# Feed-forward gate by seven block products for eight, down product in chunks of four feature tiles between those jobs

**Profiler page.** The page is one execution under the profiler, slowest core; times in us unless marked ns, Lnnn a source line. Parts: engine busy times, 40 slices in busy tenths (PEclk is TensorE's granted clock), DMA queues, the critical chain, the costliest instruction groups (busy, mean ns, idle before and its releaser), DMA issues.

```text
span 3562.4 us, 50566 instructions
## 1 busy us (share of the span) xinstructions
PE 3527.7 (99%) x21758; PEld 2893.4 (81%) x21758; DVE 1806.2 (51%) x2434; ACT 1266.4 (36%) x1919; POOL 338.7 (10%) x323
## 2 busy tenths in 40 slices
PE   8999999999999999999999999999999999999998
PEld 8887888877788887888887888888887777888887
DVE  5445434455543445544344544434767767665444
ACT  5434322344432233332234433223533333543222
POOL 2011101100110111110010211002000000010000
PEclk9999999999999999999999999999999999999999
DMA  7213332321333233332322223233323222533232
GB/s 234 77 57 96 96 95 92 98 72 58 102 95 95 93 97 91 102 98 83 108 90 84 61 80 101 89 101 95 93 89 89 72 66 75 184 110 107 89 101 77
DMA packets 325569, 337.65 MB, mean 95 GB/s; under 512 B 12256, under 2 KB 306402, under 8 KB 325090
## 3 DMA queue, kind: packets, MB, share of 16 engines
q1 hardware_dynamic: 325058, 334.33, 30.5%
q10 hardware_dynamic: 288, 0.09, 0.0%
HBM read 319.69 MB, written 14.68 MB: 94 GB/s over the span
## 4 chain that ended last, share of the span: by engine, by line
PE 94%; DVE 4%; ACT 1%; issue 0%; POOL 0%; ACTq 0%; DVEq 0%; POOLq 0%
PE P L97 92%; PE P L100 2%; DVE lo L118 1%; DVE sP L148 0%; DVE sA L118 0%; DVE rw_S L118 0%; POOL sP L161 0%; DVE x L118 0%; ACTq L165 0%; DVE ds L126 0%; DVE rw_S L126 0%; DVE rw_k L126 0%; POOL sA L161 0%; DVE rw_kk L118 0%; DVE rw_dc L138 0%
## 5 line engine op out<-in xcount | busy, mean ns | idle before, releaser
L97 PE MATMUL P<-aH,lo 128*128 128x512 f32 x2840 | 1131.8, 399 | 3.1 <-DVE q L126 1.4
L97 PE MATMUL P<-aH,hi 128*128 128x512 f32 x2840 | 1106.9, 390 | 0.0
L97 PE MATMUL P<-aL,hi 128*128 128x512 f32 x2840 | 1106.3, 390 | 0.0
L111 ACT ACTIVATE hi<-raw 128x1024 fp32r<-128x1024 f32 (+2 forms) x607 | 610.2, 1006 | 1054.8 <-PE P L97 1050.7
L118 DVE TENSOR_TENSOR lo<-raw,hi 128x1024 fp32r<-128x1024 f32 (+2 forms) x607 | 748.2, 1249 | 246.9 <-ACT hi L111 246.8
L97 PEld LDWEIGHTS P<-aH,lo 128*128 128x128 f32 x2840 | 533.2, 188 | 130.8 <-issue 16.2
L97 PEld LDWEIGHTS P<-aH,hi 128*128 128x128 f32 x2840 | 533.0, 188 | 113.0
L97 PEld LDWEIGHTS P<-aL,hi 128*128 128x128 f32 x2840 | 533.6, 188 | 110.8 <-issue 5.3
L97 PE MATMUL P<-bH,lo 128*128 128x512 f32 x832 | 324.8, 390 | 0.0
L97 PE MATMUL P<-bH,hi 128*128 128x512 f32 x832 | 323.7, 389 | 0.0
L97 PE MATMUL P<-bL,hi 128*128 128x512 f32 x832 | 323.7, 389 | 0.0
(11 more groups left out here) (316 smaller groups left out, 4063.3 us busy)
## 6 DMA issues: line engine op xcount, KB each, us to landing
raw<-in_w_ffn_in_dram SPq DMA_DIRECT2D x176, 512.0 KB, 3.6
raw<-in_w_in_dram SPq DMA_DIRECT2D x163, 512.0 KB, 3.8
raw<-in_w_ffn_out_dram SPq DMA_DIRECT2D x96, 384.0 KB, 3.0
raw<-in_w_ffn_dram SPq DMA_DIRECT2D x62, 512.0 KB, 3.8
raw<-in_w_o_dram SPq DMA_DIRECT2D x26, 512.0 KB, 3.5
raw<-in_w_mem_kv_dram SPq DMA_DIRECT2D x16, 512.0 KB, 5.9
raw<-in_w_ffn_out_dram SPq DMA_DIRECT2D x16, 512.0 KB, 3.4
held_dram<-hold SPq DMA_DIRECT2D x24, 256.0 KB, 2.2
```

The source lines that it names most:

```text
L97: return self.e.matmul(out, l, r, start=start, stop=stop, skip_group_check=skip) if self.e else Nothing()
L111: return self.e.activation(out, in_, func, scale=scale)
```

**Old kernel.**

| | us |
|---|---|
| median of 3 runs (3561.81 to 3565.52) | 3563.68 |
| profiled execution, first to last instruction | 3562.4 |
| TensorE busy in it | 3527.7 (99%) |
| VectorE busy | 1806.2 (51%) |
| ScalarE busy | 1266.4 (36%) |
| GpSimd busy | 338.7 (10%) |

**Task.**

```python
def _swiglu(x, w_in, w_out):
    gu = x @ w_in
    return (jax.nn.silu(gu[..., :D_FF]) * gu[..., D_FF:]) @ w_out
...
        x = x + _swiglu(_rmsnorm(x, g_ffn[i]), w_ffn_in[i], w_ffn_out[i])
```

**Modification.** Every gate job from gate 4 on (9 of 11 in each of the four layers) makes its two output tiles from block products. The weights of the job are cut in 2 x 2 blocks (even and odd contraction tiles; first and second 128 columns), the activations as well (even and odd tiles; first and second 256 tokens). A product over a block has four j, each a pair of contraction tiles, and 256 columns of tokens, so 4 x 3 matmuls; eight such products are the job as it was. Now seven are made (`FORMS`), four of them from sums of weight blocks (S1 to S4, `combine` on VectorE) and four from sums of activation blocks (T1 to T4). Products that enter more than one result stay in PSUM as partial sums, and ScalarE copies four intermediate values out (`snap`); VectorE adds those to the two banks (`s_sum`).

- The sums of activations are made once per layer: `t_in` (ScalarE, two tiles times gain), `t_sum` (VectorE, four differences of 256 columns), `t_high` (ScalarE, 1024), `t_low` (VectorE, 1024), for four j. They are put into the list behind the norm, between the steps of gate 2 and up 2 and behind them.
- The weights of a seven-product job are four units of hi and lo, in this order: A11 A12, S1 S2, A22 (512 elements), S3 S4. They come from a pair of neighbouring raw buffers, both freed at the fourth split.
- The down product takes chunks of 4, 4, 4, 4 and 6 feature tiles. Each of the first four is cut in four units of two output tiles, and a unit stands behind each of the gate and up jobs that follow the chunk. Its weights have a buffer of their own, raw_side, in the place of the keys and values of the memory attention (kv), which are reloaded for the next layer at its norm. bH and bL shrink to 12 tiles.
- Layer 1's norm comes after 8 steps, as in the other layers. The constants of the scan are loaded again before the first pair of heads of the second model, since kept2 lies over them.

```diff
+CHUNKS = [(0, 4), (4, 4), (8, 4), (12, 4), (16, 6)]
+SEVEN = ("ffn_gate",)
+
+
+def ffn_steps(l):
+
+    jobs = ffn_jobs(l, ("w_ffn_in", l), ("w_ffn_out", l), CHUNKS, FF, "ffn_gate", "ffn_up", "x", 2 * l + 1, 2 * l + 2 if l + 1 < DEPTH else 9)
+    ups = {j.arg: j for j in jobs if j.post == "ffn_up"}
+    gates = {j.arg: j for j in jobs if j.post == "ffn_gate"}
+    downs = {f0: j for (f0, n), j in zip(CHUNKS, [j for j in jobs if j.name[0] == "down"])}
+    first = abreast([gates[0], ups[0]]) + jobs_steps([gates[2], ups[2]])
+    main = first[:8] + [Step("norm", 2 * l + 1, pe=2.5, lat=4.0), Step("fetch_side", l)] + first[8:]
+    for j in range(4 if SEVEN else 0):
+        for i, name in enumerate(("t_in", "t_sum", "t_high", "t_low")):
+            main.insert(22 + 9 * j + 2 * i, Step(name, 2 * l + 1, j))
+    before = 0
+    for f0, n in CHUNKS[1:]:
+        side = job_steps(downs[before])
+        for s in side:
+            s.side = True
+        units, at = [side[i:i + len(side) // 4] for i in range(0, len(side), len(side) // 4)], 0
+        for c in range(f0, f0 + n, 2):
+            for job in (gates[c], ups[c]):
+                main += seven_steps(job) if job.post in SEVEN else job_steps(job)
+                if at < 4:
+                    main += units[at]
+                    at += 1
+        before = f0
+    return main + job_steps(downs[before])
...
+FORMS = (("A11", 0, 0, "X", ("B", 0, 0)), ("S1", 1, 0, "Y", ("T", 0)), ("A22", 2, None, "Z2", ("T", 3)), ("A12", 0, 1, "Z1", ("B", 1, 0)),
+         ("S2", 1, 1, "X", ("T", 1)), ("S4", 3, 1, "Y", ("B", 1, 1)), ("S3", 3, 0, "X", ("T", 2)))
+SNAPS = {0: "m1", 1: "m5", 2: "z2", 4: "u2"}
+
+
+def seven_steps(job):
+
+    return [Step("smm", job, i, j, j + 2, pe=0.72) for i in range(len(FORMS)) for j in (0, 2)]
...
-        jobs = ffn_jobs(l, ("w_ffn_in", l), ("w_ffn_out", l), [(0, 12), (12, 10)], FF, "ffn_gate", "ffn_up", "x", 2 * l + 1,
-                        2 * l + 2 if l + 1 < DEPTH else 9)
-        main = abreast(jobs[:2]) + jobs_steps(jobs[2:])
-        cut = 10 if 2 * l + 1 == SUMS_LATER else 8
-        stage([0, 1, 2, 3], main[:cut] + [Step("norm", 2 * l + 1, pe=2.5, lat=4.0)] + main[cut:])
+        stages.append(([0, 1, 2, 3], ffn_steps(l)))
...
+                    turn += 2
+                u, (P, Q) = unit[job.name], bank[job.name]
+                if ja == 0:
+                    order += {0: [("split_high", u + 3), ("split_low", u + 2)], 1: [("split_low", u + 3)], 4: [("split_high", u + 4)],
+                              5: [("split_high", u + 5), ("split_low", u + 4)], 6: [("split_high", u + 6), ("split_low", u + 5)]}.get(i, [])
+                order.append(("smm", job, i, ja, jb, u, P, Q))
+                if jb == 4 and i in SNAPS:
+                    order.append(("snap", job, SNAPS[i], P, Q))
+                if jb == 4 and i >= 5:
+                    h = i - 5
+                    later = [("s_sum", job, h, (P, Q)[h])]
+                    soon += [(1 + 2 * h, ("s_act", job, h)), (3 + 2 * h, ("s_low", job, h))]
...
-                plan.append((job.W, k0, kc, cg, job.width))
+                unit[key] = plan.plain(job.W, k0, kc, cg, job.width, s.side)
...
+    def smm(job, i, ja, jb, u, p, q):
+
+        _, group, a, place, (kind, *x) = FORMS[i]
+        u, n, b = u + group, job.norm, p if place in ("Y", "Z1") else q
+        o = P[:, b, 0:256] if place in ("X", "Z1") else P[:, b, 256:512]
+        hi, lo = K.seven_weights(u, a)
+        if ja == 0:
+            if i < 2:
+                take(b)
+            for last, what in ((2, "m1"), (3, "m5"), (4, "z2"), (6, "u2")):
+                if i == last:
+                    e.wait_ge(*S.snap.at((job.name, what)))
+            e.wait_ge(*S.weight_lo.at(u))
+        for j in range(ja, jb):
+            if kind == "B":
+                k, cols = 2 * j + x[0], slice(256 * x[1], 256 * x[1] + 256)
+                e.wait_ge(*S.norm_lo.at((n, k)))
+                H, L = m["aH"][:, k, cols], m["aL"][:, k, cols]
+            else:
+                e.wait_ge(*S.t_low.at((n, j)))
+                H, L = m["tH"][j][:, x[0], :], m["tL"][j][:, x[0], :]
+            e.mm(o, lo[:, j, :], H, i < 2 and j == 0, False, True)
+            e.mm(o, hi[:, j, :], L, False, False, True)
+            t = e.mm(o, hi[:, j, :], H, False, j == 3, True)
+        if jb == 4:
+            done = {2: [u], 3: [u], 4: [u], 6: [u]}.get(i, [])
+            t.then_inc(*S.product.up(("seven", job.name, i), *[("unit", y) for y in done]))
...
+    def snap(job, what, p, q):
+
+        done, place, out = {"m1": (0, P[:, q, 0:256], m["kept"][:, 0, 0]), "u2": (4, P[:, q, 0:256], m["kept"][:, 0, 1]),
+                            "z2": (2, P[:, q, 256:512], m["kept2"][:, 0, :]), "m5": (1, P[:, p, 256:512], m["kept2"][:, 1, :])}[what]
+        e.wait_ge(*S.product.at(("seven", job.name, done)))
...
+    def t_in(n, j):
+        if j == 0:
+            e.wait_ge(*S.square_sum.at((n, KT - 1)))
+        if j >= 2:
+            e.wait_ge(*S.t_sum.at((n, j - 2)))
+        for i in range(2):
+            k = 2 * j + i
+            e.wait_ge(*S.evict.at(("x", n, k)))
+            t = e.act(m["ta"][j % 2][:, i, :], m["x"][:, k, :], ACT.Copy, v[:, GAIN[n] + k:GAIN[n] + k + 1])
+        t.then_inc(*S.t_in.up((n, j)))
+
+    def t_high(n, j):
+        e.wait_ge(*S.t_sum.at((n, j)))
+        e.act(m["tH"][j][:, :, :].rearrange("p i n -> p (i n)"), m["tt"][j % 2][:, :, :].rearrange("p i n -> p (i n)"), ACT.Copy
+              ).then_inc(*S.t_high.up((n, j)))
...
+    def combine(u, part):
+
+        r, s = K.raw_pair(u), m["sums"]
+        A11, A21, A12, A22 = [r[:, :, 128 * i:128 * i + 128] for i in range(4)]
+        S1, S2 = s[:, :, 0, :], s[:, :, 1, :]
+        if part == 0:
+            K.landed(e, u)
+            e.wait_ge(*S.meansq.at(K.plan.units[u].norm))
+            if K.plan.units[u].sums_before is not None:
+                e.wait_ge(*S.weight_lo.at(K.plan.units[u].sums_before))
+            e.tt(S1, A21, A22, ALU.add).then_inc(*S.combine.up((u, "S1")))
+            e.wait_ge(*S.combine.now())
+            e.tt(S2, S1, A11, ALU.subtract).then_inc(*S.combine.up((u, "S2")))
+        else:
+            e.tt(A21, A11, A21, ALU.subtract).then_inc(*S.combine.up((u, "S3")))
+            e.wait_ge(*S.combine.at((u, "S2")))
+            e.wait_ge(*S.weight_lo.at(u))
+            e.tt(A12, A12, S2, ALU.subtract).then_inc(*S.combine.up((u, "S4")))
...
+    def s_sum(job, h, b):
+
+        key = (job.name, job.c0, h)
+        w, y = m["scr"][:, h, :], m["scr"][:, 2 + h, :]
+        o = w if job.post == "ffn_gate" else y
+        o2 = o.rearrange("p (a n) -> p a n", a=2)
+        e.wait_ge(*S.product.at(("seven", job.name, 5 + h)))
+        e.wait_ge(*S.snap.at((job.name, "u2")))
+        if h == 0:
+            t = e.tt(o2, m["kept"][:, 0], P[:, b, :].rearrange("p (a n) -> p a n", a=2), ALU.add)
+        else:
+            t = e.tt(o2, m["kept2"][:, :, :], P[:, b, 0:256].unsqueeze(1).to_broadcast([128, 2, 256]), ALU.add)
+        t.then_inc(*S.evict.up(("sum", job.name, h)))
+        e.wait_ge(*S.evict.now())
+        if job.post == "ffn_gate":
+            e.wait_ge(*S.rstd.at(job.norm))
+            e.tt(w, w, m["R"][:, :], ALU.mult).then_inc(*S.evict.up(key))
...
+    def t_sum(n, j):
+
+        a, t = m["ta"][j % 2], m["tt"][j % 2]
+        B11, B12, B21, B22 = a[:, 0, 0:256], a[:, 0, 256:512], a[:, 1, 0:256], a[:, 1, 256:512]
+        e.wait_ge(*S.t_in.at((n, j)))
+        if j >= 2:
+            e.wait_ge(*S.t_high.at((n, j - 2)))
+        e.tt(t[:, 0, :], B12, B11, ALU.subtract).then_inc(*S.evict.up())
+        e.tt(t[:, 2, :], B22, B12, ALU.subtract)
+        e.wait_ge(*S.evict.now())
+        e.tt(t[:, 1, :], B22, t[:, 0, :], ALU.subtract).then_inc(*S.evict.up())
+        e.wait_ge(*S.evict.now())
+        e.tt(t[:, 3, :], B21, t[:, 1, :], ALU.subtract).then_inc(*S.t_sum.up((n, j)))
+
+    def t_low(n, j):
+        e.wait_ge(*S.t_high.at((n, j)))
+        e.tt(m["tL"][j][:, :, :], m["tt"][j % 2][:, :, :], m["tH"][j][:, :, :].bitcast(F32), ALU.subtract).then_inc(*S.t_low.up((n, j)))
 
     def norm_low(n, k):
         gc = GAIN[n]
...
-        if u < len(K.plan):
-            W, k0, kc, c0, w = K.plan[u]
-            s, n = u % NSLOT, kc * w
-            if u >= NSLOT:
-                e.wait_ge(*S.weight_lo.at(u - NSLOT))
-            e.dma(m["raw"][s][:, 0:n].rearrange("p (k n) -> p k n", n=w),
-                  d[W[0]][W[1], k0 * 128:(k0 + kc) * 128, c0:c0 + w].rearrange("(k p) n -> p k n", p=128)
-                  ).then_inc(*S.weights_in[s].up(u, by=16))
+    freed = {}
+    for i, load in enumerate(K.plan.loads):
+        freed.setdefault(load.after, []).append(i)
+
+    def fetch(i):
+        x = K.plan.loads[i]
+        s, n, w = x.slot, x.kc * x.width, x.width
...
+              ).then_inc(*S.weights_in[s].up(i, by=16))
 
     def split_low(u):
         if u > 2:
```

More of the change, by code:

```diff
@@ L27, with ring_slot @@
 AHEAD = 3
+RING = 12
+def ring_slot(l, f):
```

(31 more changed lines are left out.)

205 lines of the change are left out of this document (171 added, 34 removed).

**Predicted.** TensorE was taken to bound the kernel, busy 3527.7 of 3562.4 us. 3562.4 - 29.9 (matmuls) + 36 (late sums) + 1.7 (norm) + 8 (clock) = 3578.2, plus 1.3 for the median: 3579.5 us, 0.45% slower; range 3557 to 3598.

**Outcome.** Run time stayed within half a per cent, up by 0.42%.

| | us |
|---|---|
| before, median of 4 runs (3561.81 to 3566.62) | 3564.60 |
| after, median of 4 runs (3577.66 to 3580.95) | 3579.43 |
| ratio, with its 95% interval | 1.0042 (1.003 to 1.0054) |
| profiled execution after, first to last instruction | 3575.9 |

The account below looks back on a forecast made before the run.

Parts of the forecast that it names:

- What TensorE saves: 36 gate jobs of 84 matmuls of 256 columns for 48 of 512: 0.83 us less each, -29.9 us.
- half the columns at half the time: Rival: in the gate jobs 256-column matmuls take 0.1133 us, saving 49 us in all; 3560.4 us, chance 0.03.
- The line of sums: Activation sums late for each layer's first seven-product job: TensorE waits some 5 then 4 us, 9.0 per layer, +36 us.
- The clock: After the waits in each layer's first seven-product job, half rate for 4 us: 2 us per layer, +8 us.
- The rival that the clock holds: Sums late for each layer's first seven-product job, but no loss of clock: 3571.5 us, chance 0.13.
- Layer 1's norm: Asked for after 8 steps in place of 10, while GpSimd still ends its late squares: TensorE waits +1.7 us.
- The chunks, the side loads, the steady jobs at nothing: Feed-forward: 24 more evictions per layer, side buffer loads and steady seven-product jobs hide behind TensorE, cost nothing.
- The rival of steady stalls: A PSUM copy or low half 0.5 us late in each of 36 jobs: +18 us, 3597.5 us, chance 0.12.
- The sum: Whole kernel: 3562.4 - 29.9 + 36 + 1.7 + 8 = 3578.2 us span; 3579.5 us with 1.3 for the median.
- The step from span to median: Whole kernel: the median of the runs lies 1.3 us above the profiled span, added to the forecast span.
- The limit below which the wait would have left the kernel faster: Wait ahead of each layer's first seven-product job: under 6.9 us per layer (27.7 / 4) the change would be faster.
- it's a line, not a load: Argument against sums not late (3535.5 us, chance 0.08): they run through both engines in turn, despite 46% and 40% load.

Follow-up runs that it names:

- e4: The change with 38 and 24 matmuls that nobody reads filling the two waits in product two of gate 4: 3572.67 us, ratio 1.0024 to the kernel before.
- e5: The change with the activation sums taken apart and put ahead of up 2's evictions, layer 1's norm after 10 steps again: 3538.94 us, ratio 0.9928 to before.
- e1: The change without seven-product jobs and activation sums; down product chunks, side loads and norm after 8 steps stay: 3565.99 us, ratio 1.0005 to the kernel before.
- e2: The change with the interleaved steps of the activation sums moved as a whole eight places earlier in the list: 3570.33 us, ratio 1.0016 to the kernel before.
- e3: The change with the interleaved steps of the activation sums moved as a whole four places earlier in the list: 3570.36 us, ratio 1.0016 to the kernel before.

**Why the prediction was right.**

- **What TensorE saves**: forecast -29.9, measured -27.4 by the period of the steady part. The mechanism is as given and the term 9% too large: 84 x 0.1196 is 0.02 us short of the job as it runs, and the matmuls right behind the job are up to 0.24 us apart. The formula of the Trainium skill (TensorE: Matmul & The Clock Gate, section Back-to-back issue gap), which the page gives for isolated matmuls and by which 42.7 us would be saved, doesn't hold for this stream, whose matmuls stay 0.12 us apart. To take the start to start times of the earlier trace rows was the better choice. The rival "half the columns at half the time" (49 us) falls with it.
- **The line of sums**: product three was forecast at 381.95 and came at 381.79, 8.84 us late where 9.0 was the term; 35.4 us for the four layers, forecast 36. The two idle stretches are 4.69 and 2.89 us, not 5 and 4. The rest of the 8.84 is that the profile counts idle time from a matmul's end and not from when the next was due, and that the six matmuls of j = 2 and j = 3 take longer. The line is no longer for it: in e4, where they run at full rate, product three comes at 381.75. The same two waits stand in all four layers, 30.7 us in eight. e5 shows that this is the cause of the loss and not only beside it: with the sums done in time the kernel is 40 us faster, of which 1.7 are layer 1's norm.
- **The clock**: forecast 2 us per layer, measured 1.3 with e4, so +5.3 in place of +8. It fell as the earlier trace rows led one to expect, and it stayed low for 3.6 us after matmuls had resumed at 380.98, near the 4 that were taken. But up to product three (0.8 us) the low rate cost next to nothing, and behind it 14 matmuls came 0.213 us apart and not 0.24: 14 x 0.093 is the 1.3 of layer 0 (12 to 16 matmuls in the four layers). The rival that the clock holds is out by the windows.
- **Layer 1's norm**: +1.7 forecast, 1.7 in the waits. (954.24 - 5.44 is 948.80, not 948.75, which changes nothing.)
- **The chunks, the side loads, the steady jobs at nothing**: e1 for the first two, the windows at 100 of 100 for the last. In the steady part ScalarE sits idle 0.3 us or more ahead of each copy out of PSUM but one (at 483.21, and TensorE doesn't stop there), that is, it is there before the product is:

```profile
413.72 0.39 ACT L119 ACTIVATE kept<-P 128x256 f32<-128x256 f32 x1 [0.31 <-PE P L105]
```

The copy takes 0.39 us, not the 0.465 of the earlier trace rows. The rival of steady stalls is out.

- **The sum**: 3562.4 - 27.4 + 35.4 + 5.3 + 1.7 = 3577.4 beside a span of 3575.9. The forecast span was 3578.2, 2.3 too high; within it a saving taken 2.5 us too large and a clock taken 2.7 us too dear cancelled. The step from span to median, 1.3 us by the base, is 3579.43 - 3575.9 = 3.5 here, since the profiled execution is the fastest of the four; that is 2.2 too low and cancels the 2.3. So the agreement of 3579.5 with 3579.43 to a tenth is luck; some 2 us would have been earned. The limit below which the wait would have left the kernel faster is 28.2 / 4 = 7.05 us by the forecast's own terms (29.9 - 1.7), not 27.7 / 4; the measured wait is above both.
- **Where my reasoning failed was behind the prediction**, in e2 and e3. I took "it's a line, not a load" seriously for the change and then moved the line as a whole, as if each of its steps would keep its distance to the evictions. For e3 I also took the clock's price for the 1.3 us per layer of the change, and it was 1.7. What e5 does is different: it takes the steps that depend on nothing late out of the line.

**What to carry to other kernels.**

Where engines work in a written order, a new chain of small steps over two engines is priced by walking it step by step against the time that its reader needs it, with all that stands between its steps; the busy shares (46% and 40% before the change) say nothing on it: e5 has VectorE busier in this stretch and TensorE never stops. Place such steps by what they depend on, the earliest first and apart from work that waits for matmuls: the same sums cost some 40 us in one order and 1 to 2 in another. Before a fast algorithm is judged, price its smaller matmuls by start to start times: seven products for eight saved 7% of a job here, and the 27 us of 36 such jobs were less than one badly placed chain took back.
